# Last attention's scores as three products of rounded parts, a residue-ordered copy of x, and listed engine orders for the first attention

## What was changed

Four things change. The query and key tiles of the last attention's scores are rounded by ScalarE, and VectorE writes the remainders; the scores are then three products of these parts with the mask products together at the unit's end. The rotated values go into separate tiles first (`nqf`, `ksf`). In the first attention a copy of the two parts of x is kept in residue order (`xht`, `turned_low`), from which the dilated row products load. The raw x is transposed in the mix stage, after a second load from memory (`xa`), and no longer in the first attention. The first attention's stretch gets listed orders for TensorE, ScalarE and VectorE, and the lists from the convolution's end on are new, with the split tasks in them.

```diff
@@ make_order
-    extra += [(ATT["raw", k], ("x_raw", k)) for k in range(8)]
+    extra += [(ATT["turned", k], ("x_turn", k)) for k in range(8)]
...
-    o += [("split_oa", h) for h in range(4)]
-    o += whole(*[("gb", c, j) for c in range(4) for j in range(2)])
+    o += [("x_again",)] + [("split_oa", h) for h in range(4)]
+    for f in range(8):
+        o += whole(("gb", f // 2, f % 2))
+        if 3 <= f < 7:
+            o += [("x_raw", 2 * f - 6), ("x_raw", 2 * f - 5)]
...
+SPLIT_Q_AT = {(0, 1): 0, (0, 2): 4, (0, 3): 12, (1, 0): 20, (1, 1): 22, (1, 2): 26, (1, 3): 34}
+SPLIT_K_AT = 20
...
+STRETCHES['', 'att'] = {
+    "tensor": {
+        0: [('x_in', 0), ('x_in', 6), ('x_in', 2), ('x_in', 1), ('x_in', 4)], 1: [('x_in', 5)],
...
+    "scalar": [
...
+    "vector": [
...
 STRETCHES['conv', ''] = {
...
@@ mm
-                    h, l = (t.rearrange("p (i r) -> p r i", r=4)[:, at, :] for t in (h, l))
+                    w.wait_ge(*told("xh", "turned", k))
+                    w.wait_ge(*told("xl", "turned", k))
+                    h, l = (t[:, at * 128:(at + 1) * 128] for t in (xht[:, k, :], turned_low(k)))
@@ scores_n, on TensorE
-            w.wait_ge(*told("rope_done", "k", n, p))
+            w.wait_ge(*told("split_lo", "k", p))
+            w.wait_ge(*told("split_lo", "q", p, qb))
+            qh, ql, kh, kl = q_hi(p, qb), nqr[p][:, :, qs], k_hi(p), ksT[:, :, p, :]
             for j in range(cnt):
-                w.wait_ge(*told("rope_done", "q", p, i0 + j))
+                for x, (q, k) in enumerate(((qh, kh), (qh, kl), (ql, kh))):
+                    for f, bank in enumerate(two):
+                        hf = slice(64 * f, 64 * f + 64)
+                        e.matmul(bank[:, j * N:(j + 1) * N], q[hf, i0 + j, :], k[hf, n, 0:N], start=j == 0 and x == 0,
+                                 stop=False)
+            for j in range(cnt):
                 for f, bank in enumerate(two):
-                    hf = slice(64 * f, 64 * f + 64)
-                    e.matmul(bank[:, j * N:(j + 1) * N], nqr[p][hf, i0 + j, qs], ksT[hf, n, p, 0:N], start=True,
-                             stop=False)
-                for f, bank in enumerate(two):
-                    m = e.matmul(bank[:, (j + 1) * N - 128:(j + 1) * N], idb, cab, start=False, stop=True)
+                    m = e.matmul(bank[:, (j + 1) * N - 128:(j + 1) * N], idb, cab, start=False, stop=j == cnt - 1)
@@ ScalarE
+        def x_turn(k):
+            w.wait_ge(*told("xh", 0, k))
+            e.copy(blocks(xht[:, k, :], 4), order(xh[:, k, :], 4)).then_inc(*tell("xh", "turned", k))
+        def x_again():
+            after("ret")
+            for b in range(4):
+                e.dma_start(xa[:, b, :], a["x"][0, b * 128:(b + 1) * 128, :]).then_inc(*tell("dist", "x_again", b, by=16))
+        def split_k(p):
...
+            e.copy(k_hi(p), ksf[:, :, p, :]).then_inc(*tell("split_hi", "k", p))
+        def split_q(p, qb):
...
+            e.copy(q_hi(p, qb), nqf[p][:, :, qb * 128:qb * 128 + 128]).then_inc(*tell("split_hi", "q", p, qb))
@@ VectorE
+        def x_turn(k):
...
+            e.tensor_copy(blocks(turned_low(k), 4), order(xl[:, k, :], 4)).then_inc(*tell("xl", "turned", k))
+        def split_k(p):
+            w.wait_ge(*told("split_hi", "k", p))
+            e.tensor_tensor(ksT[:, :, p, :], ksf[:, :, p, :], k_hi(p), ALU.subtract).then_inc(*tell("split_lo", "k", p))
+        def split_q(p, qb):
+            c = slice(qb * 128, qb * 128 + 128)
+            w.wait_ge(*told("split_hi", "q", p, qb))
+            e.tensor_tensor(nqr[p][:, :, c], nqf[p][:, :, c], q_hi(p, qb), ALU.subtract).then_inc(*tell("split_lo", "q", p, qb))
```

More of the change, by code:

```diff
@@ L405, in some @@
         return out
+    splits = {r: [("split_q", p, qb)] for (p, qb), r in SPLIT_Q_AT.items()}
+    splits[SPLIT_K_AT].insert(0, ("split_k", 1))
     for r in range(len(UNITS) + LAG + 1):
+        o += splits.get(r, [])
         for G in GROUPS:
@@ L480 @@
        "lse": 63, "pick": 68, ("mix", 0): 86, ("mix", 1): 100, ("mix", 2): 103, ("mix", 3): 108,
-       ("raw", 0): 33, ("raw", 1): 42, ("raw", 2): 49, ("raw", 3): 62, ("raw", 4): 65, ("raw", 5): 65,
-       ("raw", 6): 67, ("raw", 7): 67}
+       ("turned", 0): 12, ("turned", 1): 20, ("turned", 2): 30, ("turned", 3): 40, ("turned", 4): 48,
+       ("turned", 5): 58, ("turned", 6): 66, ("turned", 7): 74}
 RET = {("decay", 0, 0): 2, ("ret", 0, 0): 13, ("gated", 0, 0): 26, ("decay", 0, 1): 4, ("ret", 0, 1): 16,
@@ L538 @@
 STRETCHES = {}
+STRETCHES['', 'att'] = {
+    "tensor": {
+        0: [('x_in', 0), ('x_in', 6), ('x_in', 2), ('x_in', 1), ('x_in', 4)], 1: [('x_in', 5)],
+        2: [('x_in', 7)], 7: [('x_in', 3)], 45: [('turn_qk', 'q', 0, 1)], 50: [('turn_qk', 'q', 0, 3)],
+        57: [('turn_qk', 'q', 0, 0)], 60: [('turn_qk', 'q', 0, 2)], 78: [('turn_qk', 'k', 0, 0)],
+        80: [('turn_qk', 'k', 0, 1)], 88: [('scores', 0)], 91: [('scores', 1)], 93: [('turn_qk', 'k', 0, 2)],
+        99: [('probs', 0)], 106: [('scores', 2)], 111: [('probs', 1)], 121: [('values', 0)],
+        127: [('turn_qk', 'k', 0, 3)], 134: [('values', 1)], 138: [('probs', 2)], 139: [('scores', 3)],
+        144: [('turn_qk', 'q', 1, 0)], 148: [('turn_qk', 'q', 1, 2)], 153: [('turn_qk', 'q', 1, 3)],
+        155: [('turn_qk', 'q', 1, 1)], 156: [('probs', 3)], 172: [('turn_qk', 'k', 1, 0)],
+        178: [('scores', 4)], 183: [('values', 2)], 196: [('probs', 4)], 198: [('turn_qk', 'k', 1, 2)],
+        200: [('turn_qk', 'k', 1, 3)], 203: [('turn_qk', 'k', 1, 1)], 205: [('scores', 5)],
+        206: [('scores', 6)], 215: [('values', 4)], 217: [('probs', 5)], 219: [('probs', 6)],
+        223: [('values', 3)], 231: [('values', 5)], 232: [('scores', 7)], 242: [('turn_qk', 'q', 2, 3)],
+        243: [('turn_qk', 'q', 2, 0)], 246: [('turn_qk', 'q', 2, 2)], 255: [('turn_qk', 'q', 2, 1)],
+        260: [('probs', 7)], 267: [('turn_qk', 'k', 2, 2)], 268: [('turn_qk', 'k', 2, 0)],
+        270: [('turn_qk', 'k', 2, 1)], 272: [('values', 6)], 278: [('scores', 8)], 279: [('values', 7)],
+        283: [('scores', 9)], 289: [('probs', 8)], 290: [('turn_qk', 'k', 2, 3)], 293: [('scores', 10)],
+        298: [('values', 8)], 299: [('scores', 11)], 303: [('probs', 9)], 313: [('probs', 10)],
+        318: [('values', 9)], 320: [('probs', 11)], 325: [('mix_pick',)], 329: [('values', 11)],
+        340: [('values', 10)], 346: [('mix', 0)], 351: [('mix', 1)], 358: [('mix', 2)], 365: [('mix', 3)],
+    },
+    "scalar": [
+        ('x_norm', 0), ('x_norm', 1), ('x_norm', 2), ('x_norm', 3), ('w_part', 0), ('x_in', 0), ('x_in', 6),
+        ('x_in', 2), ('w_part', 1), ('x_in', 1), ('x_in', 5), ('w_part', 3), ('w_part', 2), ('w', 1),
+        ('x_turn', 6), ('x_in', 7), ('x_in', 4), ('x_in', 3), ('x_turn', 3), ('w', 2), ('q', 0, 1),
[15 rows of a table added]
+        ('probs', 5), ('norm_qk', 'q', 2, 1), ('values', 3), ('probs', 6), ('values', 5), ('q', 2, 3),
[3 rows of a table added]
+        ('values', 6), ('w', 18), ('turn_qk', 'k', 2, 0), ('scores', 8), ('values', 7), ('v', 2, 2),
+        ('v', 2, 0), ('w', 19), ('v', 2, 1), ('probs', 8), ('scores', 9), ('v', 2, 3), ('scores', 10),
+        ('w', 20), ('values', 8), ('scores', 11), ('rq', 0, 0), ('rq', 0, 1), ('probs', 9), ('mix_log',),
+        ('rk', 0, 0), ('values', 9), ('probs', 10), ('w', 21), ('probs', 11), ('mix_pick',), ('values', 11),
+        ('w', 22), ('rk', 0, 1), ('values', 10), ('rv', 0, 1), ('rv', 0, 0), ('rv', 0, 2), ('w', 23),
+        ('rv', 0, 3), ('rg', 0, 0, 0), ('w', 24), ('rg', 0, 0, 1),
+    ],
+    "vector": [
+        ('x_norm', 0), ('x_norm', 2), ('x_norm', 1), ('x_norm', 3), ('w_part', 0), ('x_in', 0), ('x_in', 6),
+        ('w_part', 1), ('x_in', 2), ('x_in', 1), ('w_part', 2), ('w_part', 3), ('w', 1), ('x_in', 3),
+        ('x_turn', 3), ('x_in', 4), ('x_in', 5), ('x_in', 7), ('w', 2), ('q', 0, 1), ('x_turn', 1),
[3 rows of a table added]
+        ('x_turn', 0), ('x_turn', 7), ('norm_qk', 'k', 0, 0), ('x_turn', 4), ('norm_qk', 'k', 0, 1),
[16 rows of a table added]
+    ],
+}
@@ L546 @@
[L546 to L551, removed]
@@ L578 @@
-        266: [('values_n', 1, 3, 1, 2)],
+        11: [('sum_squares', 3)], 52: [('turn_rs',)], 96: [('compress', 0), ('compress', 1)],
+        98: [('x_out', 0, 1)], 104: [('x_out', 1, 1), ('compressed_v',)],
+        115: [('compressed_k',), ('x_out', 0, 0)], 122: [('x_out', 2, 1)],
+        139: [('cmp_scores', 0, 1), ('gates',), ('x_out', 1, 0), ('cmp_scores', 0, 0)],
+        147: [('x_out', 2, 0), ('cmp_scores', 0, 2)], 148: [('cmp_scores', 0, 3)], 154: [('cmp_turn', 0, 1)],
+        155: [('cmp_turn', 0, 0)], 159: [('x_out', 3, 1)], 165: [('cmp_turn', 0, 2)],
@@ new lines @@
+        171: [('cmp_turn', 0, 3), ('cmp_scores', 1, 1)], 175: [('cmp_scores', 1, 0)],
+        185: [('x_out', 3, 0), ('cmp_scores', 1, 2)], 186: [('cmp_scores', 1, 3)], 191: [('cmp_turn', 1, 0)],
+        193: [('cmp_turn', 1, 1)], 197: [('cmp_turn', 1, 2)],
```

(101 more changed lines are left out.)

245 lines of the change are left out of this document (116 added, 129 removed), and 40 rows, old and new, of the table STRETCHES.

## What the kernel has to compute

```python
# first layer: 12 heads of 128, in three groups (window, dilation) = (128,1), (512,4), (2048,16)
xn = rmsnorm(x, norm1_g)
qa, ka, va, qr, kr, vr, gr, gate_a, gate_b = [xn @ wl[:, bounds[i]:bounds[i + 1]] for i in range(9)]
o, lse = dilated_group(qa[:, :, hs], ka[:, :, hs], va[:, :, hs], slopes[hs], window, dilation)   # blocks of 128 along each residue
y = sigmoid(gate_a) * (o_a @ w_proj_a) + sigmoid(gate_b) * (o_r @ w_proj_b)
x = x + y @ w_out
...
# last layer: 16 query heads of 64 in 4 key groups, 512 positions; q_rot, k_slc, k_win are after the rotation
s_s = einsum('bqgid,bqgnld->bqginl', qr, kg) * scale      # selected keys: here all causal ones
s_w = einsum('bqgid,bkgd->bqgik', qr, kw) * scale         # window of 512: the same causal set
return g[..., 0:1] * o_c + g[..., 1:2] * o_s + g[..., 2:3] * o_w
```

## Baseline

| what | value |
|---|---|
| median of three runs | 2024.55 us (2023.58 to 2025.02) |
| the profiled execution's own time | 2023.14 us |
| its span | 2021.3 us |
| granted TensorE clock | 0.999 of full |
| PE busy | 1984.8 us (98%) |
| PE weight loads busy | 1646.6 us (81%) |
| DVE busy | 1049.7 us (52%) |
| ACT busy | 775.9 us (38%) |
| share of PE in the chain that ended last | 88% |

### Profiler output for the unedited kernel

The page is one execution under the profiler, slowest core; times in us unless marked ns, Lnnn a source line. Parts: engine busy times, 40 slices in busy tenths (PEclk is TensorE's granted clock), DMA queues, the critical chain, the costliest instruction groups (busy, mean ns, idle before and its releaser), DMA issues.

```text
span 2021.3 us, 22797 instructions
## 1 busy us (share of the span) xinstructions
PE 1984.8 (98%) x9502; PEld 1646.6 (81%) x9502; DVE 1049.7 (52%) x1415; ACT 775.9 (38%) x1236; POOL 81.6 (4%) x132
## 2 busy tenths in 40 slices
PE   7999999999999999999999999999999999999998
PEld 6899987888888888888888888888888877876676
DVE  4443447545454446643244455554554455767785
ACT  4555563332333323342133222222122223367874
POOL 0000000000000000000000000000000000013441
PEclk9999999999999999999999999999999999999999
DMA  5121222222222232333323323323323245220012
GB/s 208 63 84 63 84 79 73 89 89 83 88 84 84 84 104 84 92 108 93 104 92 96 104 88 101 104 83 104 104 84 104 95 129 152 73 95 1 22 51 65
DMA packets 186502, 181.25 MB, mean 90 GB/s; under 512 B 4896, under 2 KB 162976, under 8 KB 186400
## 3 DMA queue, kind: packets, MB, share of 16 engines
q1 hardware_dynamic: 182912, 172.41, 27.4%
q10 hardware_dynamic: 3488, 7.38, 1.3%
HBM read 173.49 MB, written 4.19 MB: 88 GB/s over the span
## 4 chain that ended last, share of the span: by engine, by line
PE 88%; ACT 4%; DVE 4%; issue 2%; DMA 1%; POOL 0%; ACTq 0%; SPq 0%; DVEq 0%; POOLq 0%
PE bank L1068 77%; PE bank L1274 2%; PE bank L1168 1%; PE bank L1288 1%; PE bank L1300 1%; ACT tmp L1320 1%; ACT wh L1336 1%; PE bank L1157 1%; DVE wl L1795 1%; PE bank L1196 1%; ACT L1320 0%; DMA cm<-in_c_nsa 0%; PE bank L1078 0%; PE bank L1277 0%; ACT th L1695 0%
## 5 line engine op out<-in xcount | busy, mean ns | idle before, releaser
L1068 PE MATMUL bank<-xh,wh 128*128 128x512 f32 x1352 | 533.2, 394 | 2.4 <-DVE wl L1795 2.4
L1068 PE MATMUL bank<-xh,wl 128*128 128x512 f32 x1352 | 527.1, 390 | 0.0
L1068 PE MATMUL bank<-xl,wh 128*128 128x512 f32 x1352 | 526.7, 390 | 0.0
L1795 DVE TENSOR_TENSOR wl<-raw,wh 128x2048 fp32r<-128x2048 f32 (+2 forms) x154 | 342.1, 2224 | 261.3 <-ACT wh L1336 261.2
L1336 ACT CAST wh<-raw 128x2048 fp32r<-128x2048 f32 (+2 forms) x154 | 285.1, 1854 | 395.1 <-PE bank L1068 388.9
L1068 PEld LDWEIGHTS bank<-xh,wh 128*128 128x128 f32 x1352 | 253.4, 187 | 55.8 <-issue 5.1
L1068 PEld LDWEIGHTS bank<-xh,wl 128*128 128x128 f32 x1352 | 253.3, 187 | 54.0
L1068 PEld LDWEIGHTS bank<-xl,wh 128*128 128x128 f32 x1352 | 253.5, 188 | 51.6 <-issue 0.7
L1068 PE MATMUL bank<-wh,xh 128*128 128x512 f32 x512 | 212.6, 415 | 3.6 <-DVE tmp L2143 3.6
L1068 PE MATMUL bank<-wl,xh 128*128 128x512 f32 x512 | 201.5, 394 | 0.0
L1068 PE MATMUL bank<-wh,xl 128*128 128x512 f32 x512 | 201.3, 393 | 0.0
(11 more groups left out here) (270 smaller groups left out, 2595.2 us busy)
## 6 DMA issues: line engine op xcount, KB each, us to landing
raw<-in_w_in SPq DMA_DIRECT2D x49, 1024.0 KB, 4.9
raw<-in_a_w_in SPq DMA_DIRECT2D x32, 1024.0 KB, 5.7
raw<-in_w_up SPq DMA_DIRECT2D x16, 1024.0 KB, 5.3
raw<-in_w_down SPq DMA_DIRECT2D x16, 1024.0 KB, 5.6
raw<-in_w_proj_b SPq DMA_DIRECT2D x8, 1024.0 KB, 5.0
raw<-in_a_w_out SPq DMA_DIRECT2D x8, 1024.0 KB, 5.6
raw<-in_w_out SPq DMA_DIRECT2D x4, 1024.0 KB, 4.8
raw<-in_w_kv SPq DMA_DIRECT2D x4, 1024.0 KB, 4.9
```

The lines of the kernel that those rows point to most:

```text
L1068: m = e.matmul(o, p, q, start=k == 0 and n == 0, stop=k == K - 1 and n == 2)
L1795: m = e.tensor_tensor(lo, r, hi, ALU.subtract)
```

## Forecast, written ahead of the run

TensorE was taken to bound both the first and the last attention. Savings of 8 + 1 + 12 us, about 21 to 23 us, gave 2002 us, between 1991 and 2014 us.

## Timing with the edit

Run time went down by 1.3%.

| | before | after |
|---|---|---|
| median | 2024.14 us | 1998.33 us |
| lowest to highest | 2023.58 to 2025.02 us | 1998.04 to 1999.73 us |
| ratio, 95% interval | | 0.9873 [0.9856, 0.9891] |
| span of the profiled execution | 2021.3 us | 1996.2 us |

The medians are those of four executions each, the profiled one after the change among them; they differ by 25.8 us. In the kernel after, the weight product of line 1068 stands on line 1203, the score product of 1274 on 1411 and the mask product of 1277 on 1415.

The account below looks back on a forecast made before the run.

Parts of the forecast that it names:

- TensorE bounds the change: In both attentions: TensorE busy 173.5 of 180 us in the last, products without a gap in the first.
- Residue copy: First attention's dilated products: weights read without a stride save 8 us.
- The two halves of the term: First attention: some 45 changes of operation at 0.13 us, 6 us; 576 products in runs, perhaps 2 us more.
- Listed order of the first attention: First attention: the listed order may take away 1 or 2 us of stalls; 1 us entered the sum.
- Last attention: Last attention's scores: 64 blocks give 13 to 22 us, some 18, of which 12 were counted.
- the block's price: Last attention, 512 keys: 0.70 us plus at most 0.2 drain, against 1.06 us, so 0.2 to 0.35 us less.
- Shorter blocks should gain as much: Last attention: with mask products gathered, shorter blocks gain as much as 512 keys, 0.2 to 0.35 us each.
- the 12 of 18 forecast: Last attention: 12 of some 18 us realised, as splits load ACT and DVE and their chain shows more often.
- Halves of the partitions run side by side: Last attention's scores: products of rounded parts on the two partition halves overlap, so 512 keys take 0.70 us plus drain.
- the way to the slower side: Last attention: halves don't overlap, 1.4 us per 512 keys, scores cost 9 us more, 2032 us; any slower outcome given 0.04.
- Full clock: Last attention: TensorE's 173.5 of 180 us busy was taken at full clock.
- The terms 8, 1 and 12 us: Savings summed: 8 us strided reads and 1 us listed order in the first attention, 12 us in the last.

Follow-up runs that it names:

- the last two kernels: Changed kernel with common order and strided reads in the first attention: 2014.72 us; kernel before with new lists from the convolution's end, less split tasks: 2017.47 us.

## Afterwards

### Why the prediction was right, and where its sum was not

The forecast was 2002 us, between 1991 and 2014 us, and faster. Measured were 1998.33 us against 2024.14 us, 25.8 us less. The main cause is that TensorE, which bounds the kernel, has less to do and waits less in three places. The first attention gained 11.5 us, by weights read without a stride and by its listed orders: the stretch up to the first retention product is 15.0 us shorter, of which 3.5 us reappear in the mix stage with the raw transposes. The last attention gained 8.3 us, by three products of rounded parts in place of each float32 product. The key and value stage, between the convolution layer and the last attention, gained 6.3 us by the new lists of tasks there. The tail is 1.1 us longer. The direction and the total were right; of the terms, one fitted, two were mis-sized in opposite directions, and one was missing.

- **TensorE bounds the change.** Right. Before and after it is busy 98% of the span, and its share of the chain that ended last rose from 88% to 93%.
- **Residue copy: 8 us from weight loads that no longer show.** Right. With only the strided reads put back, in the listed order, the first attention took 8.0 us more, and the kernel took 2007.42 us, 9.0 us more than the changed one. The weight load took 315 ns against 189 ns. The first product after another operation held PE 0.44 us with the stride and 0.32 us without, and the mean distance of starts in a run of products was 0.236 us against 0.229 us. The two halves of the term were off in opposite directions: there are 40 such changes of operation in that kernel (36 in the kernel before) and not 45, so 4.8 us and not 6 us, and the run of the other 536 products is worth some 3.7 us and not 2 us. The Trainium skill, "SBUF — State Buffer", section "Door 1: The DMA port swizzle", says that consecutive accesses to SBUF run at full bandwidth when at least two fall into one line of 16 bytes, and that each crossing to a new line costs something; four float32 are 16 bytes, and the trace's 315 ns against 189 ns agree in kind.
- **Listed order of the first attention: 1 or 2 us.** Mis-sized. The step that failed is the price of the order by the stalls of the kernel before (2.8 us of idle PE in that stretch). With the common order put back there the kernel took 2009.44 us, 11.0 us more, and the first attention 9.3 us more: PE idled 5.9 us there under the common order and 0.05 us under the lists, and the clock was at half for 3.4 us behind two of the waits, which loses some 1.6 us. With the order and the strided reads undone together the kernel took 2014.72 us and the first attention 17.1 us more, so there the two costs add (9.3 and 8.0 us). But that first attention was also 5.6 us slower than in the kernel before at equal products, by 2.4 us of idle PE and some 3.2 us of half clock: with sixteen more copy tasks on ScalarE and VectorE, and without the raw transposes between the products, the common order waits more than it did; which of the two brings the waits was not tried. These 5.6 us the lists had to win back first; against the kernel before they and the copy together gained 11.5 us.
- **Last attention: 13 to 22 us of TensorE time, 12 us of them realised.** Mis-sized. The step that failed is the block's price: for a block of 512 keys 0.70 us plus a drain of at most 0.2 us was forecast, and 0.2 to 0.35 us less. It took 0.89 us, the upper edge, because the first pair holds PE 0.34 us and the last 0.32 us, so the gain was 0.17 us. "Shorter blocks should gain as much" failed too. Up to the operation behind the unit's mask products, by medians, a unit of four 128-key blocks went from 2.45 to 1.93 us, one of two 256-key blocks from 1.58 to 1.13 us, one of a 384-key block from 0.94 to 0.85 us, and one of a 512-key block from 1.16 to 1.01 us. Over 4, 8, 16 and 16 units that is 9.6 us, not 18. With the scores alone back in float32 the kernel took 2006.20 us, 7.8 us more; its last attention was 7.9 us longer, 9.7 us of PE busy time less 1.8 us of added idle time. The share realised, 8 of 10, was better than the 12 of 18 forecast.
- **Halves of the partitions run side by side.** Right, and the way to the slower side that was named (1.4 us a block, 2032 us) did not come. Six products of 512 columns reach the mask in 0.89 us. The Trainium skill, "TensorE: Matmul & The Clock Gate", section "Part 3: Packing small matmuls — row/col tiling", states that products on distinct row groups run at the same time; this trace agrees.
- **Not in the sum: the new lists from the convolution's end on.** The prediction looked for idle PE in the last attention only. The kernel before, with nothing but these lists changed, took 2017.47 us against 2023.55 us, 6.1 us less, and 4.1 to 5.0 us less among executions of equal mean clock (0.999). Its key and value stage is 7.0 us shorter: three waits of 6.8 us in all went away, one of 0.3 us grew to 2.1 us, and six products moved to the tail, which is 1.4 us longer. In its last attention the lists gave nothing on balance (186.7 against 186.9 us), and 3.4 us of it are at half clock, where the profiled execution of the kernel before has full clock.
- **Full clock.** The prediction worked at full clock, which the profiled execution of the kernel before has until its last 4.3 us. The changed kernel has not: behind the wait of 2.1 us for ScalarE ahead of the first scores the clock is at half for 3.4 us, some 1.6 us lost.

The terms 8, 1 and 12 us stand against 8.0, 3.5 and 8.3 us of stretch, with 6.3 us forgotten: that the total was near is in part luck, because the missing term and the excess in the scores nearly cancelled. The 3.5 us are what the first attention's 11.5 us leave beside the 8.0 us by which the first retention product came later with the strided reads alone put back.

### What to carry to other kernels

A new order of tasks is priced by every wait of the bounding engine in its whole stretch, not only where the computation changes; here 6.8 us of listed waits stood in plain sight one stage earlier. Stalls seen in the old kernel are no upper bound for what an order is worth in the new one, as faster products and added helper tasks make new stalls that the order must hide. A strided weight operand costs little in a long run of products and much at each change of operation, so count the changes. And where parts undone one by one don't add up, compare them stage by stage with the granted clock beside each stage, before the parts are called dependent: here they added in the first attention (8.0 and 9.3 us alone, 17.1 us together), and only the whole times did not.

### What the runs showed of the hardware that was not expected

In the kernel whose program issues three products on one half of the partitions and then three on the other, the trace has them starting in pairs, one from each half, and neither the time (1998.45 and 1998.33 us) nor the last attention (178.6 us in both) differs. The pairs start 10 ns apart there and 3 ns in the changed kernel. The Trainium skill, "TensorE: Matmul & The Clock Gate", section "Part 3: Packing small matmuls — row/col tiling", calls the products strictly first in, first out in start and end. Were products of one half 0.23 us apart, and the other half's three not started before them, a 512-key unit would need about 1.15 us, an estimate from the distance of starts, and it took 0.89 us; here the measurement decides. Where between the program and the engine the two threes are interleaved is not shown.

The float32 pair of 512 columns in two passes took 1.06 us to the mask products, and three pairs of rounded parts took 0.89 us. So the rounded form saved a sixth at 512 columns, and at best 28% of a unit with its masks (1.58 to 1.13 us for two blocks of 256 keys).

The granted clock fell to half, for 3.4 or 6.8 us, after short waits of PE. In all seven kernels with the new lists it fell within 2.1 us after the wait of 2.1 us ahead of the first scores, and with the common order in the first attention it fell 0.8 us after waits of 1.35 and 1.00 us. Length of wait alone doesn't settle it: in the kernel with the common order and the strided reads it fell at 316.5 us, behind waits of 0.2 and 0.7 us that the kernel before has as well, at full clock. Executions that were not profiled show it in their mean clock. Beside the last two kernels the kernel before ran at 0.999, 0.998, 0.997, 0.996 and 0.995 of full clock and took 2021.80 to 2022.05, 2022.73 to 2024.36, 2024.99, 2027.03 and 2028.48 us: one and the same program spreads over 6.7 us with its clock. The changed kernel ran at 0.998 or 0.999 each time.
